# Merge-gate weights as two fp32r halves with three products each, in place of plain float32

## The diff under test

The gate units leave the list of unsplit weights, so each goes through the split: 24 more high halves on ScalarE and 24 more low halves on VectorE. The 128 own columns of `h`, until now read as plain float32 from `OWNW`, are split once into `OWNH` and `OWNL`. The gate's products go from `whole_two` (two float32 products to a unit) to `by_two` (six fp32r products to a unit). The first four units are split ahead of step 0, and the four of each later step during the step before.

```diff
-WHOLE = ("w1", "mod", "g", "a", "lg", "q", "out_", "wo")
+WHOLE = ("w1", "mod", "g0", "g1", "g2", "g3", "a", "lg", "q", "out_", "wo")
...
+        OWNH = at("OWNH", [P, KT, P], F32R, 183.5)
+        OWNL = at("OWNL", [P, KT, P], F32R, 187.5)
...
             act.wait_ge(s["own_ready"], 1)
+            act.wait_ge(*unit_used("w1v1"))
+            act.activation(OWNH[:], OWNW[:, :, HALO:], ACT.Copy).then_inc(s["own_hi"], 1)
+            for k in QK:
+                hi(f"gate_lru0{k}")
             put(LGTOK[:], 0, HW, unit_used("lg3"), "lg_out")
...
+            def gate_hi(u, n):
+
+                if u < NST and FILL[u][0][0] == "gate":
+                    hi(f"gate_{FILL[u][0][1]}{FILL[u][0][2]}{n}")
+
             for u in range(NST):
                 turned_p(u, 0)
+                gate_hi(u + 1, 0)
                 turned_p(u, 1)
...
                 turned_p(u, 2)
+                gate_hi(u + 1, 1)
                 turned_p(u, 3)
+                gate_hi(u + 1, 2)
                 if u < NST - 1:
                     exps(u + 1)
+                gate_hi(u + 1, 3)
...
                 if kind == "gate":
-                    whole_two(PS[:, 7, :], f"gate_{job[1]}{job[2]}", OWNW, part, KT, HALO)
+                    pe.wait_ge(s["own_lo"], 1)
+                    by_two(PS[:, 7, :], f"gate_{job[1]}{job[2]}", OWNH, OWNL, part)
                     return
...
+            dve.wait_ge(s["own_hi"], 1)
+            dve.tensor_tensor(OWNL[:], OWNW[:, :, HALO:], OWNH[:].bitcast(F32), ALU.subtract).then_inc(s["own_lo"], 1)
+            for k in QK:
+                low(f"gate_lru0{k}")
             taps(0, 22, 24)
             q_low(0)
             taps(0, 24, TAPS)
...
+                def gate_low(n):
+
+                    if u + 1 < NST and FILL[u + 1][0][0] == "gate":
+                        low(f"gate_{FILL[u + 1][0][1]}{FILL[u + 1][0][2]}{n}")
+
+                gate_low(0)
+                gate_low(1)
                 used(FILL[u][0])
                 if u in SMALL:
                     small_used(u)
+                gate_low(2)
                 outputs(u)
+                gate_low(3)
```

More of the change, by code:

```diff
@@ L276, in build @@
             st_ready st_crossed cb_ready hid_ready cout_mm kvc_ready g_out cv_ready cv_masked conv_step
-            own_ready q_out gate_mm gate_out lg_out qt_mm qs_ready lgt_mm lg_gelu att_sc att_mxd
+            own_ready own_hi own_lo q_out gate_mm gate_out lg_out qt_mm qs_ready lgt_mm lg_gelu att_sc att_mxd
             att_mx att_ex att_tg att_ev att_pg att_oo att_step small_mm small_used g_diag fill_used gm_ready ln_sq
```

## The computation

```python
gm_conv, gm_nsa, gm_lru = jnp.split(jax.nn.sigmoid(h @ w_merge[l] + b_merge[l]), N_BRANCH, axis=-1)
merged = gm_conv * y_conv + gm_nsa * y_nsa + gm_lru * y_lru
x = x + g1 * (merged @ w_out[l])
```

## Baseline

| what | value |
|---|---|
| time, median of 3 runs | 481.7 us (481.43 to 483.5) |
| the profiled execution: its time, its span | 481.45 us, 479.7 us |
| spans of the 8 cores | 469.0 to 479.7 us |
| busy share: TensorE, VectorE, ScalarE | 89%, 73%, 47% |
| VectorE busy in 225-235, 235-245, 245-255, 255-265, 265-275 us | 9.79, 8.25, 9.14, 6.45, 7.39 of 10 us |
| TensorE busy in each of these five stretches | 10.00 of 10 us |
| share of the chain that ended last: TensorE, DMA, VectorE, ScalarE | 71%, 13%, 7%, 4% |
| plain float32 products of line 1059 on that chain | 19.0% |

### Profiler output for the unedited kernel

How to read it: one execution, slowest core, us unless ns; L and a number is a source line. 1 busy time by engine, 2 the same in 40 slices (tenths; PEclk the granted TensorE clock), 3 DMA queues, 4 the chain that set the end, 5 groups by cost and what they waited for, 6 DMA issues and landing times.

```text
span 479.7 us, 5500 instructions; the slowest of 8 cores (469.0 to 479.7 us)
## 1 busy us (share of the span) xinstructions
PE 427.1 (89%) x1931; PEld 317.2 (66%) x1931; DVE 348.1 (73%) x647; ACT 224.8 (47%) x333; POOL 6.5 (1%) x24
## 2 busy tenths in 40 slices
PE   0646999899999998999999999999996999989974
PEld 0535888677778986556767666766443888867753
DVE  3779980879299775969976749484345798788864
ACT  2367320612344468442433331362145896676771
POOL 5000000000000000000000000000000000000000
PEclk9998899899999998998999997999997999999987
DMA  8999730514426483895489797857598799999941
GB/s 236 346 289 320 226 113 0 175 46 89 172 99 229 91 300 102 254 318 217 158 225 330 237 277 265 306 179 260 174 309 306 230 299 330 348 327 309 329 195 44
DMA packets 34571, 108.65 MB, mean 226 GB/s; under 512 B 7536, under 2 KB 8432, under 8 KB 34544
## 3 DMA queue, kind: packets, MB, share of 16 engines
q1 hardware_dynamic: 30384, 107.28, 68.8%
q10 hardware_dynamic: 4160, 1.03, 1.1%
HBM read 106.74 MB, written 0.52 MB: 224 GB/s over the span
## 4 chain that ended last, share of the span: by engine, by line
PE 71%; DMA 13%; DVE 7%; ACT 4%; issue 3%; SPq 0%; DVEq 0%; ACTq 0%
PE PS L1059 19%; PE PS L932 10%; PE PS L889 9%; DMA RAWU<-units 8%; PE PS L1042 7%; PE PS L1120 5%; PE PS L1099 4%; PE PS L1274 3%; DMA X<-x 3%; PE PS L991 3%; PE PS L955 3%; PE PS L1108 3%; DMA WM<-mod 2%; DVE LOU L344 1%; DVE XR L1471 1%
## 5 line engine op out<-in xcount | busy, mean ns | idle before, releaser
L1059 PE MATMUL PS<-RAWU,OWNW 128*128 128x512 f32 x128 | 62.1, 618 | 0.0
L344 DVE TENSOR_TENSOR LOU<-RAWU,HIU 128x1024 fp32r<-128x1024 f32 x30 | 36.2, 1221 | 29.1 <-ACT HIU L338 28.9
L762 ACT ACTIVATE PT<-PS 128x512 f32<-128x512 f32 (+1 forms) x32 | 16.6, 542 | 68.7 <-PE PS L1108 68.7
L338 ACT ACTIVATE HIU<-RAWU 128x1024 fp32r<-128x1024 f32 x30 | 31.4, 1058 | 21.4 <-PE PS L889 15.3
L1322 DVE CUSTOM_DVE_ANT_0 MP<-MP,CROW,COLS 128x1024 f32<-128x1024 f32 x24 | 30.3, 1280 | 11.1 <-DMA MP<-mod_rest 10.9
L1059 PEld LDWEIGHTS PS<-RAWU,OWNW 128*128 128x128 f32 x128 | 23.4, 199 | 20.2 <-issue 19.8
L881 PE MATMUL PS<-IDENT,X 128*128 128x128 f32 x64 | 12.6, 369 | 22.8 <-DVE X L1309 22.8
L344 DVE TENSOR_TENSOR LOU<-RAWU,HIX 128x1024 fp32r<-128x1024 f32 x25 | 30.1, 1222 | 3.2 <-ACT HIX L338 2.8
L1513 DVE SCALAR_TENSOR_TENSOR CACC<-CVI,COLS,CACC 128x128 f32<-128x128 f32 x120 | 32.3, 344 | 0.1
L1120 PEld LDWEIGHTS PS<-V,PT 128*128 128x128 f32 x208 | 26.5, 192 | 8.8 <-issue 7.7
L889 PE MATMUL PS<-HH,HIU 128*128 128x512 f32 x64 | 27.0, 421 | 3.9 <-DVE HL L1354 3.8
(11 more groups left out here) (255 smaller groups left out, 933.4 us busy)
## 6 DMA issues: line engine op xcount, KB each, us to landing
RAWU<-units SPq DMA_DIRECT2D x119, 512.0 KB, 8.7
MP<-mod_rest SPq DMA_DIRECT2D x24, 512.0 KB, 7.2
RAWX<-units SPq DMA_DIRECT2D x21, 512.0 KB, 11.3
WM<-mod SPq DMA_DIRECT2D x16, 512.0 KB, 11.5
X<-x SPq DMA_DIRECT2D x8, 512.0 KB, 13.1
RAWU<-mod_rest SPq DMA_DIRECT2D x8, 512.0 KB, 6.0
BM<-b_merge SPq DMA_DIRECT2D x3, 512.0 KB, 6.0
ST<-ST ACTq DMA_DIRECT2D x4, 252.0 KB, 5.9
```

The costliest lines, as they stand in the source:

```text
L338: act.activation(high_half(name), raw(name), ACT.Copy).then_inc(s["w_hi"], 1)
L344: dve.tensor_tensor(low_half(name), raw(name), high_half(name).bitcast(F32), ALU.subtract).then_inc(s["w_lo"], 1)
L762: act.activation(PT[:, q % 2, 0:n, :].rearrange("p a b -> p (a b)"), PS[:, 4 + TI[u, k] % 2, 0:n * P], ACT.Copy).then_inc(s["att_ev"], 1)
L1059: last = pe.matmul(out, h[:, k, first:first + P], w[:, i, :], start=(k == 0), stop=(k == nk - 1))
```

## Expected

TensorE was taken to bound the attention steps, with VectorE becoming the limit after the change. 7.2 + 4.9 + 2.6 + 2 + 2 - 1.4 = 17.3 us of delay gave 499 us, between 488 and 508.

## Timing with the edit

Change in run time: +3.2%.

Timed beside each other, the kernel before took 482.6 us (median of four runs, 481.43 to 485.18) and the changed kernel 1.032 times as long, with an interval of 1.0239 to 1.0401; its profiled execution took 497.78 us. In three of the changed kernel's runs one die was granted a mean clock of only 0.80 to 0.86 and the time was 527.79 to 535.37 us; these runs are left out of the ratio. So the change made the kernel slower by about 15 us.

What follows compares the result with a forecast made beforehand.

Steps and rivals of the forecast that it cites:

- late start: Ahead of the first maxima: ScalarE's splits move LGTOK near 209 us and VectorE's work precedes QL; first maxima 7.2 us later.
- The saving on TensorE: In the attention steps' gate parts: 0.36 us less for each of 24 parts, 8.6 us of TensorE.
- The duration of a low half: On VectorE: each of the 24 added low halves takes 1.22 us.
- The growth of the steps: Attention steps: VectorE's low halves add 4.9, 2.6, 2 and 2 us in steps 0-3; step 4 hides them; step 5 gains 1.4.
- The way to the other side: Halves fit into ScalarE's and VectorE's waits, units land early, TensorE's 8.6 us remain: 473 us; faster by over 0.5%: chance 0.06.

## Looking back

### Why the prediction was right

The main cause of the slowdown is VectorE, with 9.5 of the 16.65 us that were lost up to the last head's maxima (the row maxima of the scores, one set for each head); the other 7.1 us are a late start that ScalarE's order caused. The change gave VectorE a low half of 1.22 us for each of 24 weight units, 20 of them inside the attention steps 0 to 4, and in steps 0 to 3 it had only 0.2 to 3.7 us to spare (length less busy time of each step before); there it became the limit: 15.57 us in each of steps 1 to 3, without a pause, against 13.5 to 14.7 us that TensorE had needed. With the order at the start mended, and the low halves of the steps made, the kernel took 1.022 times as long as before on its chip (interval 1.015 to 1.029); with them left out it took 0.994 times as long (0.991 to 0.997). That is 12.6 us from these low halves, but for another order of two of them in step 4.

Point by point, on the core that was slowest before and after:

- The saving on TensorE, 0.36 us a gate part by durations of float32 and fp32r products, was right: a part fell from 1.72 to 1.38 us, 0.34 us. The Trainium skill, "FP8 and Floating Point Precision", section TensorE Precision Notes, says that true FP32 takes four passes through the array; the trace agrees, with 0.86 us for a float32 product of 128x512 and 0.23 us for an fp32r one, 3.8 times.
- The duration of a low half, taken from the same operation elsewhere, held: 1.22 us. The Trainium skill, "VectorE: DVE Perf Modes", section "The TRN2 errata", gives (N+151)/0.96 ns for an fp32 tensor_tensor add; the estimate from it for 1,024 columns is 1,224 ns, and the trace agrees with 1,220 ns. But four of them were priced at four durations, 4.9 us, and they added less to a step: VectorE's busy time grew by 4.6 us in step 0 (10.19 to 14.79 us) and by 4.2 to 4.3 us in each of steps 1 to 3, in part because an instruction that waits for nothing starts about 0.1 us before the recorded end of the one ahead of it (two low halves, 2.36 us from 238.70, and the next instruction at 240.97).
- The late start was forecast as 7.2 us and measured as 7.1. ScalarE waited for the fourth weight unit, whose transfer ended at 208.51 us and whose high half began at 208.53, before it moved LGTOK, the result of the lg part, at 209.50 us (forecast: near 209). The agreement to 0.1 us is partly luck: the changed kernel's core reached the last scan of the recurrence, which precedes all this, 1.0 us earlier than in the profile before, and counted from there the start cost 8.1 us. With those four high halves moved behind the gelu of the lg part, the stretch from the last scan to the first maxima fell from 28.1 to 20.3 us; before the change it was 20.0. So the place in ScalarE's order was all but 0.3 us of the cost. VectorE's extra 5.8 us (the split of the own columns and four low halves), which the forecast named beside it, cost hardly anything once ScalarE was on time, for before the change VectorE had waited 4.4 us ahead of QL, the low half of the first queries, and 0.9 us ahead of the first maxima. The forecast also took QL for what the first scores had waited for; in the trace before, TensorE came to them at 214.50 us straight from two gate parts that began at 211.07.
- The growth of the steps was forecast as 4.9, 2.6, 2, 2, 0 and -1.4 us for steps 0 to 5 and measured as 4.55, 2.03, 0.83, 1.41, 2.19 and -1.46. The sum, 17.3 us with the start, came out as 16.65, and 16.4 at the end of the span: the feed-forward gave back 0.25 us. That the sum came so near is partly luck, for 2.7 us too much in steps 0 to 3 stands against 2.2 us too little in step 4.
- Two terms were mis-sized, in opposite ways. In steps 0 to 3 too much was charged, most of it by the 4.9 us for four low halves: the idle time of step 1, put at 2.3 us, and that of step 3, which an overflow of 2 us puts at 2.9, measured 2.3 and 2.9. Only that of step 2, also put at 2.9, was longer, 3.4 us (each is the length less VectorE's busy time, less the 0.2 us that also stays idle with the change). And step 4 was said to hide its four low halves in idle time. It had the idle time, but ahead of the low halves: VectorE waits there for a modulation row from DMA, and the low halves stand behind that row. From that row to the next maxima it took 7.47 us before (287.90 to 295.37) and 11.69 with the change (301.79 to 313.48); the row itself came 2.03 us earlier in the step, which leaves the 2.19 us measured. With two of the low halves moved behind the small sums of the convolution it took 11.70 us, for it is all work.
- That ScalarE's high halves in the steps cost nothing was implied by charging everything to VectorE. It held: with them shrunk from 1,024 to 64 columns the steps stayed at 15.57 us.
- The way to the other side, 473 us if all of TensorE's 8.6 us remained, asked too much even with the low halves of the steps for nothing. With the first high halves late and those low halves left out, steps 1 to 3 gained 4.5 us on core 1, about the 4.3 us of their twelve parts, and step 5 gained 1.3, but step 4 lost 2.7 and step 0 1.2. In step 4 VectorE stood longer at the modulation rows (14.7 us of waiting for DMA in all, 10.9 before); the loss of step 0 was not traced. That left 1.9 us in the steps, and on another chip 2.3 us of time.

### What to carry to other kernels

A cheaper product on the busiest engine is paid for with work on others: count that work step by step against the idle time of those engines there, not against their mean share (VectorE was busy for 73% of the span and still had no room for it). Idle time ahead of an instruction hides only what the program puts ahead of it, so look at what stands behind a wait for DMA. In an engine that keeps its order, an instruction that waits for a transfer delays all that follows: moving four high halves on ScalarE behind three other instructions shortened the start by 7.8 us.

### What the runs showed that was not expected

When VectorE's low halves of the steps were taken out and the start was mended, 1.9 us was left in the steps of core 1 and 2.0 in those of core 0. On core 1 the wait for the modulation rows grew: 14.7 us in seven waits (15.4 on core 1 of the second chip), against 10.9 us in three. On core 0 it grew only from 6.3 to 7.1 us, so this wait is not shown to be the cause on every core. Why these rows land no earlier was not tried.

TensorE's granted clock was 1.00 in steps 1 to 3 before; with the change it was 0.83, 0.84 and 1.00 in them. After the 6.7 us without a product in step 4 of the changed kernel, the twelve products of the next scores took 4.71 us, against 2.3 to 2.5 us in steps 1 to 3 before. But the kernel before took 4.24 us for the same products in step 4, after 1.18 us without one.

The chips differ by more than the change does: the same kernel before took 482.6, 492.86 and 508.36 us on the three chips, with less clock granted on the slower ones. Where the clock was 0.73 to 0.81, leaving the low halves out shortened steps 1 to 3 only from 46.7 to 46.3 us, against 38.0 us at a clock of 1.00: there TensorE needs nearly as long as VectorE, so the low halves cost little in these steps.
